# Twelve resident homes for expert weight pieces in place of ten, in a hybrid attention / RWKV-7 / HGRN2 / MoE step

## The chip, the cores and the metric

The kernel runs on one core of one Trainium2 chip. A core has a matrix engine (PE, with its weight loads in a row of their own, PEld), a vector engine (DVE), a scalar engine (ACT), GpSimd (POOL) and SyncE (SP). SP, ACT and POOL start DMA transfers, and sixteen DMA engines of the core carry them all. The metric is the device time of one execution in microseconds (us); lower is better. Everything is float32.

## What is computed

One layer of a diffusion trunk on two streams of 128 tokens (prompt and sample), width 1024. The part that fills most of the time is the mixture of experts, 32 of them, of which each token takes four:

```python
h = rms_norm(x, p['norm_mix_g']) * (1.0 + scale1) + shift1          # scale, shift, gate from c @ w_mod
mix, new_cache = token_mixers(h, p, lb, cache)                      # attention | RWKV-7 | HGRN2
x = x + gate1 * (mix @ p['w_out'])
h = rms_norm(x, p['norm_ffn_g']) * (1.0 + scale2) + shift2
...
logits = (h @ p['router_w']) + p['router_b']
top_logit, top_idx = lax.top_k(logits, TOP_K)                       # 4 of 32
gates = jax.nn.softmax(top_logit, axis=-1)
...
gu = xblk @ p['moe_w_gu'][e] + p['moe_b_gu'][e]                     # 1024 -> 2048, for each expert e
glu, lin = gu[:, :EXPERT_FF], gu[:, EXPERT_FF:]
act = glu * jax.nn.sigmoid(SWIGLU_ALPHA * glu) * (lin + 1.0)        # after clamping both to +-7
y = act @ p['moe_w_down'][e] + p['moe_b_down'][e]                   # 1024 -> 1024
...
x = x + gate2 * moe(h)
```

A last RMSNorm follows on both streams. The kernel reads the weights of all 32 experts once, 402.7 MB of the 459 MB that the kernel moves.

## The kernel before, in words

**Stages.** A front stage multiplies the condition vectors with `w_mod` and the tokens with `w_in`; its weights come through a ring of six slots (the table `FRONT`). Then the three mixers run: many small matmuls, with DVE and ACT between them. Then comes the output projection (`project_out`), the router, and 32 experts one after the other.

**Pieces and homes.** An expert's weights are six pieces of 2,048 KB, four of the up projection (`moe_w_gu`, pieces 0 to 3) and two of the down projection (`moe_w_down`, pieces 4 and 5): 192 pieces in all. A *home* is a region of 16 KB in each of the 128 partitions that holds one piece. There are `NHOME` = 10 of them: the six ring slots, and four regions that the mixers use as scratch before (a part of the constants, two halves of `low`, the end of `rows`). Piece k, counted over all experts, goes to home k modulo `NHOME` (`place`).

**Who waits for whom.** SP issues all loads of pieces, in the order of its program. The first ten (`expert_load` lines 451 to 481) stand there by hand, each behind a wait for the mixer, projection or router step that last uses the region; the loads of rows that the residual and the second norm need (`spread`, and `x` once more at 454) stand among them. From the eleventh on, `batch_loads` waits for `home_used` of the home, which PE raises when it has used the piece that lies there. PE (`expert`, from line 1280) waits for `home_full` of each piece. For one expert it does the bias rows (1280), 64 matmuls of the up projection (1300), the gather of the next expert's rows (1242), the scatter of the last one's result (1258), transposes (1250), and 32 matmuls of the down projection (1323). DVE and ACT work on 128 x 512 tiles between them (lines 2253 to 2267, 1678 to 1691). The loop over experts has two of them ahead (`HEAD`) and `ROUND` = 5 in its body, so that homes are known by number inside the body.

**POOL's loads.** POOL issues small loads: nineteen parameter and state loads in a row (525 to 543, `kk` first), then, once the ring slot of `("mod", 3)` is full, the constants (547) and the router's weights (548). PE waits for these two, by `mixer_in` and `const_in`, in `rw_gates(0)` (line 654), ahead of matmuls L662 and L667.
Of the kernel before, what the change touches and what calls it, by code (L numbers as in the profile page):

```python
# [22 lines left out]
P = 128  # L23
D = 1024
# [25 lines left out]
NPIECE, NHOME, HEAD, ROUND = 6, 10, 2, 5  # L50
# [10 lines left out]
def layout(items):  # L61
# [9 lines left out]
    ("ident", P), ("earlier", P), ("ones", P), ("iota", (NBATCH + 1) * P), ("iota_e", NE),  # L71
    ("cent0", P), ("excl0", P), ("cent1", P), ("excl1", P), ("halves0", 2), ("halves1", 2),
    ("hg0", 6 * P), ("hg1", 6 * P), ("after0", P), ("after1", P), ("eye", DH),
    ("merge", 6 * 3 * DH), ("diag0", DH), ("diag1", DH), ("tri", 4 * DH), ("cos", 32), ("sin", 32), ("rest", 124)])
MIXER = CONST["cent0"][0]
assert CONST_W - MIXER == SLOT
# [6 lines left out]
def constants():  # L83
# [39 lines left out]
    io = np.stack([np.concatenate([np.arange(CAP), np.arange(CAP)]) + b * CAP for b in range(NBATCH + 1)])  # L123
    put("iota", np.broadcast_to(io[None], (P, NBATCH + 1, P)))
# [58 lines left out]
def build(nc, a):  # L183
    jobs = psum_jobs()
    with ExitStack() as ctx:
# [12 lines left out]
        const = sb("const_sb", [P, CONST_W])  # L198
# [41 lines left out]
        def slots(lo, hi):  # L240
# [46 lines left out]
        moe = carve(flat, [("xe", 512), ("xeT", 512), ("glu", 512), ("sig", 512), ("lin", 512), ("act", 512),  # L287
                           ("actT", 512), ("y", 512)])
        moe.update(carve(mod_sb[:, :, :].rearrange("p g n -> p (g n)"), [("hot", 2 * CAP), ("hotg", 2 * P), ("scat", 2 * P), ("rest", 3 * P), ("bias", 512)]))
        b_down_sb = moe["actT"]  # L290
        y = [moe["y"], x_flat[:, D:D + 512]]
        bias_q = moe["bias"][0:97:32]
        gate_t = gateT_sb[:, :]
# [20 lines left out]
        home = [ring[:, j, :] for j in range(NSLOT)]  # L314
        home += [const[:, MIXER:MIXER + SLOT], low[:, 0:SLOT], rows[:, 2 * IN_W + 2 * D - SLOT:], low[:, SLOT:]]
        home_full = ring_full + [sem(f"home_full{j}") for j in range(NSLOT, NHOME)]
        home_used = ring_used + [sem(f"home_used{j}") for j in range(NSLOT, NHOME)]
# [7 lines left out]
        def landed(slot, lap):  # L325

            return 16 * (lap + 1) + (16 * FRONT_ROUNDS[slot] if slot < NSLOT else 0)
# [67 lines left out]
        def _(sp):  # L395
# [49 lines left out]
            spread(scale2[0], 4 * D, 0, "mod2_in")  # L445
            sp.wait_ge(sem("at_done"), 1)
            sp.wait_ge(sem("cache_out"), 32)
            ring_load(4, w_out[:, 0:4, :])
            sp.wait_ge(sem("hg_qL"), 8)
            sp.wait_ge(sem("hg_out"), 16)  # L450
            expert_load(0, 0, 0)
            sp.wait_ge(full[jobs["rw_y", 1] % ROT], jobs["rw_y", 1] // ROT + 1)
            for s, name in enumerate(("x_prompt", "x_sample")):
                sp.dma_start(x[:, s, :], a[name][0]).then_inc(sem("x_again"), 16)
# [10 lines left out]
            after(sp, "mixT", 1, 1)  # L465
            expert_load(1, 2, 8)
            sp.wait_ge(sem("out_upper"), 1)
            expert_load(0, 3, 3)
            sp.wait_ge(full[jobs["out", 1, 1] % ROT], jobs["out", 1, 1] // ROT + 1)
            expert_load(0, 4, 4)  # L470
# [3 lines left out]
            for s in range(2):  # L474
                for half in range(2):
                    lo = 5 * D + 512 * half
                    sp.dma_start(gate2[part64(half), s, :], rows_dram[s, lo:lo + 512].unsqueeze(0).to_broadcast([DH, 512])) \
                        .then_inc(sem("gate2_in"), 16)
            expert_load(1, 1, 7)
            sp.wait_ge(sem("gate_ready"), 1)  # L480
            expert_load(1, 3, 9)
# [21 lines left out]
            sp.dma_start(fin_g, a["final_norm_g"].unsqueeze(0).to_broadcast([P, D])).then_inc(sem("fin_in"), 16)  # L503
# [9 lines left out]
        def _(pool):  # L513
# [33 lines left out]
            pool.dma_start(const[:, P:], a["constants"][:, P:]).then_inc(sem("const_in"), 16)  # L547
            pool.dma_start(router_w[:, :, :], a["router_w"][0].rearrange("(c p) e -> p c e", p=P)).then_inc(sem("mixer_in"), 16)
# [15 lines left out]
            pool.dma_start(bias_dram, router_row).then_inc(sem("router_row_out"), 16)  # L564
            pool.wait_ge(sem("router_row_out"), 16)
# [28 lines left out]
            biases(0)  # L594
# [13 lines left out]
        def _(pe):  # L608
# [575 lines left out]
            def keep_busy(n):  # L1184

                for _ in range(n):
                    pe.matmul(bank[7][:, :], ident, C("iota")[:, 0:512], start=True, stop=True)
# [48 lines left out]
            def gather(first=False):  # L1236

                for s in range(2):
                    if first:
                        pe.wait_ge(sem("h2"), s + 1)  # L1240
                    for half in range(2):
                        mm = pe.matmul(b_misc[CAP * half:CAP * half + CAP, :], moe["hot"][:, CAP * s:CAP * s + CAP],  # L1242
# [19 lines left out]
            def set_sums():  # L1262
# [466 lines left out]
        def _(dve):  # L1729
# [415 lines left out]
            dve.wait_ge(sem("x_again"), 32)  # L2145
# [4 lines left out]
            def one_hot(e, b):  # L2150

                for s in range(2):
                    ins = ts(moe["hot"][:, CAP * s:CAP * s + CAP], cut(C("iota"), b * P, CAP), cut(pos[:, s, :], e, 1), None,
                             ALU.is_equal)
                ins.then_inc(sem("hot_ready"), 1)

            def one_hot_gated(e, b):
                for s in range(2):
                    ins = ts(moe["hotg"][:, P * s:P * s + P], cut(C("iota"), b * P, P), cut(pos[:, s, :], e, 1),
# [51 lines left out]
            dve.wait_ge(sem("router_add_in"), 16)  # L2211
# [8 lines left out]
            one_hot(0, 0)  # L2220
# [19 lines left out]
            def expert(n, e, b, e_next, b_next, first, turns, batch, more=0):  # L2240

                dve.wait_ge(sem("xe_full"), n + 1)
                one_hot(e_next, b_next)
                one_hot_gated(e, b)
                if isinstance(n, int) and n == 0:
                    dve.wait_ge(sem("gate2_in"), 16 * 4)
                    dve.wait_ge(sem("b_down_in"), 16 * 2)
                    for s in range(2):
                        tt(y[s], b_down_sb, gate2[:, s, :], ALU.mult).then_inc(sem("b_down_gated"), 1)

# [18 lines left out]
            dve.wait_ge(sem("gateT_zero"), 1)  # L2269
# [4 lines left out]
            for e in range(HEAD):  # L2274
                expert(e, e, 0, e + 1, 0, NPIECE * e, 0, 0)
            with dve.Fori(0, ROUNDS - 1) as g:
                for i in range(ROUND):
                    e = g * ROUND + (HEAD + i)
                    expert(e, e, 0, g * ROUND + (HEAD + i + 1), 0, NPIECE * (HEAD + i), g * TURNS, 0)
            for i in range(ROUND):  # L2280
                n = NE - ROUND + i
                expert(n, n, 0, (n + 1) % NE, (n + 1) // NE, NPIECE * (HEAD + i), (ROUNDS - 1) * TURNS, 0)
# [65 lines left out]
```

## Time and profile before

| what | value |
| --- | --- |
| time of the runs | 1223.33, 1225.85, 1229.00 us; median 1225.85 |
| the profiled execution | 1224.61 us, span 1222.9 us, granted PE clock 0.995 |
| busy in the span | PE 1151.1 us (94%), PEld 462.0 (38%), DVE 330.8 (27%), ACT 213.4 (17%), POOL 44.5 (4%) |
| DMA | 459.15 MB, mean 375 GB/s; SP's queue fills 87.7% of the sixteen engines' time |
| chain that ended last | PE 63%, DMA 29%, DVE 5% of the span |
| loads of pieces | 192 of 2,048 KB; from issue to landing 32.5 to 36.3 us (medians by region) |

How to read it: busy times are shares of the whole span, over stages with different limits, so what a change is worth is read in its stage. The chain that ended last goes back from the last instruction, at each step to whatever released it. A DMA has two times, the issue by its queue and its landing; in between it may stand behind others. PE's 94% does not say that PE is the limit: while it waits for a piece it idles only briefly each time.

### The profile page before, as it was taken

How to read it: one execution, taken by the hardware profiler on the slowest of the kernel's cores; microseconds unless marked ns; L12 is line 12 of the kernel's file. 1: busy time of each engine (PE TensorE's matmuls, PEld its weight loads, DVE VectorE, ACT ScalarE, POOL GpSimd, SP SyncE). 2: the span in 40 equal slices, each digit the busy share in tenths (PEclk: the TensorE clock that was granted, in tenths of full speed). 3: DMA queues.
4: the chain of work that ended last, by engine and by line, in shares of the span. 5: the costliest groups of instructions: out<-in, count | busy, mean ns of one | idle time of the engine just before them, and what ended most of it. 6: DMA issues, size and time to landing. Idle time of an engine off the chain costs nothing.

```text
span 1222.9 us, 17186 instructions
## 1 busy us (share of the span) xinstructions
PE 1151.1 (94%) x7144; PEld 462.0 (38%) x7144; DVE 330.8 (27%) x681; ACT 213.4 (17%) x381; POOL 44.5 (4%) x77
## 2 busy tenths in 40 slices
PE   4999989889999999999999999999999999999996
PEld 0435578755333333333333333333333333333332
DVE  1204777744211112221121111221111121111112
ACT  1212264422111111111111111111111111111112
POOL 0300200000000000000000000000000000000000
PEclk9999999999999999999999999999999999999999
DMA  9999000389999999999999999999999999999994
GB/s 373 315 366 401 10 2 17 139 331 400 427 427 429 429 430 429 430 430 430 431 429 430 430 429 431 430 430 431 430 430 430 430 431 428 431 429 430 430 431 205
DMA packets 44430, 459.15 MB, mean 375 GB/s; under 512 B 5269, under 2 KB 7485, under 8 KB 16609
## 3 DMA queue, kind: packets, MB, share of 16 engines
q1 hardware_dynamic: 41328, 451.46, 87.7%
q0 software_dynamic: 2576, 5.93, 1.8%
q10 hardware_dynamic: 480, 1.13, 0.2%
q8 instruction: 33, 0.54, 0.2%
q14 instruction: 13, 0.10, 0.0%
HBM read 457.02 MB, written 1.47 MB: 375 GB/s over the span
## 4 chain that ended last, share of the span: by engine, by line
PE 63%; DMA 29%; DVE 5%; issue 1%; ACT 1%; SPq 0%; DVEq 0%; ACTq 0%
PE bank L1300 23%; PE bank L1323 15%; DMA param_sb<-in_moe_w_gu_dram 14%; DMA ring<-in_moe_w_gu_dram 10%; PE bank L647 5%; DMA ring<-in_w_mod_dram 4%; PE bank L1258 4%; PE bank L1242 4%; PE bank L1057 2%; PE bank L1280 2%; DVE proj L2262 1%; PE bank L1250 1%; DMA ring<-in_w_in_dram 1%; PE bank L622 1%; PE bank L767 1%
## 5 line engine op out<-in xcount | busy, mean ns | idle before, releaser
L1300 PE MATMUL bank<-ring,proj 128*64 128x512 f32 x1216 | 270.6, 598 | 8.8 <-DMA ring<-in_moe_w_gu_dram 8.7
L1300 PEld LDWEIGHTS bank<-ring,proj 128*64 128x64 f32 x1216 | 84.7, 137 | 192.4 <-issue 171.5
L1323 PE MATMUL bank<-ring,proj 128*64 128x512 f32 x640 | 146.2, 598 | 7.0 <-DVE proj L2262 7.0
L2253 DVE TENSOR_SCALAR proj<-bank 128x512 f32<-128x512 f32 x32 | 22.1, 692 | 430.3 <-PE bank L1300 430.3
L1686 ACT ACTIVATE proj<-proj 128x512 f32<-128x512 f32 x32 | 20.2, 630 | 580.6 <-DVE proj L2253 580.6
L1300 PE MATMUL bank<-param_sb,proj 128*64 128x512 f32 x416 | 94.0, 594 | 6.7 <-DMA param_sb<-in_moe_w_gu_dram 6.7
L2267 DVE TENSOR_TENSOR proj<-bank,x_res 128x512 f32<-128x512 f32 x32 | 22.1, 691 | 247.7 <-PE bank L1323 247.7
L647 PE MATMUL bank<-ring,param_sb 128*128 128x512 f32 (+2 forms) x224 | 88.4, 550 | 0.1
L1323 PEld LDWEIGHTS bank<-ring,proj 128*64 128x64 f32 x640 | 42.9, 136 | 82.2 <-issue 78.3
L1242 PE MATMUL bank<-h_nat,mod_sb 128*64 128x512 f32 x264 | 62.5, 593 | 0.2
L647 PEld LDWEIGHTS bank<-ring,param_sb 128*128 128x128 f32 x224 | 41.7, 190 | 43.7 <-issue 37.6
L1300 PEld LDWEIGHTS bank<-param_sb,proj 128*64 128x64 f32 x416 | 29.3, 137 | 68.0 <-issue 56.0
L584 POOL DMA_DIRECT2D mod_sb<-in_moe_b_gu_dram x32 | 18.5, 579 | 869.8 <-PE bank L1280 869.8
L1300 PE MATMUL bank<-const_sb,proj 128*64 128x512 f32 x208 | 47.3, 596 | 0.1
L1300 PE MATMUL bank<-proj 128*64 128x512 f32 x208 | 47.3, 596 | 0.0
L1323 PE MATMUL bank<-param_sb,proj 128*64 128x512 f32 x192 | 43.8, 598 | 0.0
L1250 PEld LDWEIGHTS bank<-const_sb,proj 128*128 128x128 f32 x260 | 33.9, 210 | 25.8 <-DVE proj L2260 24.3
L1686 ACT ACT_TABLE_LOAD x32 | 41.1, 1283 | 0.6
L1250 PE MATMUL bank<-const_sb,proj 128*128 128x128 f32 x260 | 40.2, 297 | 0.7 <-ACT proj L1678 0.7
L622 PE MATMUL bank<-ring 128*32 128x512 f32 x192 | 28.2, 713 | 9.4 <-DMA ring<-in_w_mod_dram 9.1
L1258 PE MATMUL bank<-proj,mod_sb 64*128 64x512 f32 x128 | 36.1, 641 | 0.9 <-DVE proj L2267 0.9
L2262 DVE COPY proj<-bank 128x512 f32<-128x512 f32 x32 | 22.1, 692 | 50.0 <-PE bank L1250 50.0
(366 smaller groups left out, 1005.1 us busy)
## 6 DMA issues: line engine op xcount, KB each, us to landing
ring<-in_moe_w_gu_dram SPq DMA_DIRECT2D x76, 2048.0 KB, 34.4
ring<-in_moe_w_down_dram SPq DMA_DIRECT2D x40, 2048.0 KB, 34.9
param_sb<-in_moe_w_gu_dram SPq DMA_DIRECT2D x26, 2048.0 KB, 36.2
const_sb<-in_moe_w_gu_dram SPq DMA_DIRECT2D x13, 2048.0 KB, 36.3
proj<-in_moe_w_gu_dram SPq DMA_DIRECT2D x13, 2048.0 KB, 33.8
ring<-in_w_mod_dram SPq DMA_DIRECT2D x12, 2048.0 KB, 15.2
param_sb<-in_moe_w_down_dram SPq DMA_DIRECT2D x12, 2048.0 KB, 35.6
const_sb<-in_moe_w_down_dram SPq DMA_DIRECT2D x6, 2048.0 KB, 32.5
```

The source lines that it names most:

```text
L622: mm = pe.matmul(b[32 * q:32 * q + 32, :], keep["c_silu"].rearrange("p (c m) -> p c m", m=32)[:, k], ring[:, slot, kc * 2048 + q * 512:kc ...
L647: mm = pe.matmul(b[:, 0:w], hT[:, s, c, :], wv[:, c, :], start=(c == 0), stop=(c == KC - 1))
L1057: mm = pe.matmul(b[part][:, :], hT[:, s, 4 * upper + c, :], wv[:, c, 512 * part:512 * part + 512], start=(upper == 1 and c == 0), stop=(up ...
L1242: mm = pe.matmul(b_misc[CAP * half:CAP * half + CAP, :], moe["hot"][:, CAP * s:CAP * s + CAP], h[:, s, 512 * half:512 * half + 512], start ...
L1250: mm = pe.transpose(out[:, P * c:P * c + P], cols[:, c, :], ident)
L1258: mm = pe.matmul(acc[2 * s + half][:, :], moe["scat"][rows, P * s:P * s + P], y[s][rows, :], start=False, stop=False, skip_group_check=True)
L1280: mm = pe.matmul(b[CAP * half:CAP * half + CAP, :], ones[32 * q:32 * q + 1, 0:CAP], moe["bias"][32 * q:32 * q + 1], start=True, stop=False ...
L1300: mm = pe.matmul(b[CAP * half:CAP * half + CAP, :], xT[:, k % 4, k // 4, :], w[:, 2048 * kc + o + 512 * half:2048 * kc + o + 512 * half + ...
L1323: mm = pe.matmul(b_down[CAP * half:CAP * half + CAP, :], aT[:, k % 4, k // 4, :], w[:, D * kc + 512 * half:D * kc + 512 * half + 512], sta ...
L1686: A(moe["sig"], moe["glu"], ACT.Sigmoid, scale=ALPHA).then_inc(sem("sig_sb"), 1)
L2253: ts(moe["glu"], b_glu[:, :], LIMIT, None, ALU.min).then_inc(sem("glu_sb"), 1)
L2262: dve.tensor_copy(moe["actT"], b_down[:, :]).then_inc(sem("actT_sb"), 1)
```

## The change

The program gets `dynamic_dma_scratch_size=1024` in place of the default, and loop tiles share buffers: `xeT` lies on `xe`, `act` on `lin`, `actT` on `glu`, `gate_t` on `scat`, the bias rows of the down projection on `y[1]`, and both `y` in `x_res`. The tiles that stay and `mod_sb` move behind the constants, the router's weights to the end of `rows`, and the iota constant is one block of 128 columns in place of five (from the second batch on, positions are shifted by 64 instead; with these inputs one batch is enough). The room makes two more homes: a new buffer `spare`, which nothing else uses, and the first half of `rows` in two homes in place of one at its end. `NHOME` is 12, `ROUND` 6. The loads by hand are rewritten in the order of use.

```diff
-NPIECE, NHOME, HEAD, ROUND = 6, 10, 2, 5
+NPIECE, NHOME, HEAD, ROUND = 6, 12, 2, 6
...
+        spare = sb("spare", [P, SLOT])
...
-        scale2, shift2 = [mod_sb[:, 0:2, :].rearrange("p g n -> p (g n)"), flat[:, RR:RR + D]], h
-        LAST = 3
-        fin_g = ring[:, LAST, 0:D]
+        scale2, shift2 = [mod_sb[:, 0:2, :].rearrange("p g n -> p (g n)"), param[:, PARAM["w0"][0]:PARAM["w0"][0] + D]], h
+        LAST = 0
+        fin_g = spare[:, 0:D]
...
-        home = [ring[:, j, :] for j in range(NSLOT)]
-        home += [const[:, MIXER:MIXER + SLOT], low[:, 0:SLOT], rows[:, 2 * IN_W + 2 * D - SLOT:], low[:, SLOT:]]
+        home = [spare[:, :], rows[:, 0:SLOT], ring[:, 0, :], ring[:, 1, :], ring[:, 2, :], ring[:, 5, :],
+                const[:, MIXER:MIXER + SLOT], rows[:, SLOT:2 * SLOT], ring[:, 3, :], ring[:, 4, :], low[:, 0:SLOT], low[:, SLOT:]]
...
+            expert_load(0, 0, 0)
             sp.wait_ge(sem("rows_out"), 64)
             sp.wait_ge(sem("state_out"), 16)
             ring_load(3, w_out[:, 4:8, :])
...
             spread(scale2[0], 4 * D, 0, "mod2_in")
+            sp.wait_ge(sem("rw_bias"), 4)
+            spread(scale2[1], 4 * D, 1, "mod2_in")
             sp.wait_ge(sem("at_done"), 1)
             sp.wait_ge(sem("cache_out"), 32)
             ring_load(4, w_out[:, 0:4, :])
+            sp.wait_ge(sem("hg_out"), 16)
+            sp.wait_ge(sem("mixed"), 1)
+            expert_load(0, 1, 1)
             sp.wait_ge(sem("hg_qL"), 8)
-            sp.wait_ge(sem("hg_out"), 16)
-            expert_load(0, 0, 0)
+            expert_load(0, 2, 2)
...
             sp.wait_ge(sem("hg_done"), 1)
-            expert_load(0, 1, 1)
+            expert_load(0, 3, 3)
             sp.wait_ge(sem("mixed"), 2)
-            spread(scale2[1], 4 * D, 1, "mod2_in")
-            expert_load(0, 2, 2)
+            expert_load(0, 4, 4)
             expert_load(0, 5, 5)
             expert_load(1, 0, 6)
...
-            expert_load(1, 1, 7)
+            expert_load(1, 4, 10)
             sp.wait_ge(sem("gate_ready"), 1)
-            expert_load(1, 3, 9)
+            expert_load(1, 5, 11)
...
-            pool.dma_start(const[:, P:], a["constants"][:, P:]).then_inc(sem("const_in"), 16)
-            pool.dma_start(router_w[:, :, :], a["router_w"][0].rearrange("(c p) e -> p c e", p=P)).then_inc(sem("mixer_in"), 16)
+            pool.dma_start(const[:, P:CONST_W], a["constants"][:, P:]).then_inc(sem("const_in"), 16)
+            for part in range(2):
+                pool.dma_start(router_w[:, 4 * part:4 * part + 4, :], a["router_w"][0].rearrange("(c p) e -> p c e", p=P)[:, 4 * part:4 * part + 4]) \
+                    .then_inc(sem("mixer_in"), 16)
...
-            pool.memset(gate_t, 0.0).then_inc(sem("gateT_zero"), 1)
-            pool.memset(b_down_sb, 0.0).then_inc(sem("b_down_zero"), 1)
-            pool.wait_ge(sem("b_down_zero"), 1)
+            biases(0)
+            pool.wait_ge(sem("x_taken"), 2)
             for half in range(2):
                 pool.dma_start(b_down_sb[DH * half:DH * half + NE], a["moe_b_down"][0][:, 512 * half:512 * half + 512]) \
                     .then_inc(sem("b_down_in"), 16)
-            biases(0)
...
-                    pe.wait_ge(sem("mixer_in"), 16 * 8)
+                    pe.wait_ge(sem("mixer_in"), 16 * 9)
...
-    nc = _bacc.Bacc("TRN2", target_bir_lowering=False, num_devices=1)
+    nc = _bacc.Bacc("TRN2", target_bir_lowering=False, num_devices=1, dynamic_dma_scratch_size=1024)
```

How the change moves SP's loads, first from the rows written to memory (`mod_rows`, before the mixers) to the loads that follow the attention (`at_done`). Before:

```order
L436 DMA mod_rows<-mod_sb 4x512
L398 DMA ring<-in_w_out_dram 128x4x1024 [waits state_out,rows_out]
L413 DMA param_sb<-mod_rows 128x1024 [waits bank_free3]
L413 DMA param_sb<-mod_rows 128x1024
L413 DMA mod_sb<-mod_rows 128x1024 [waits bank_free4]
L398 DMA ring<-in_w_out_dram 128x4x1024 [waits cache_out,at_done]
L409 DMA ring<-in_moe_w_gu_dram 128x4096 [waits hg_out,hg_qL]
L454 DMA x_res<-in_x_prompt_dram 128x1024 [waits bank_full3]
```

And now:

```order
L440 DMA mod_rows<-const_sb 4x512
L413 DMA spare<-in_moe_w_gu_dram 128x4096
L402 DMA ring<-in_w_out_dram 128x4x1024 [waits state_out,rows_out]
L417 DMA param_sb<-mod_rows 128x1024 [waits bank_free3]
L417 DMA param_sb<-mod_rows 128x1024
L417 DMA const_sb<-mod_rows 128x1024 [waits bank_free4]
L417 DMA param_sb<-mod_rows 128x1024 [waits rw_bias]
L402 DMA ring<-in_w_out_dram 128x4x1024 [waits cache_out,at_done]
L413 DMA proj<-in_moe_w_gu_dram 128x4096 [waits mixed,hg_out]
L413 DMA ring<-in_moe_w_gu_dram 128x4096 [waits hg_qL]
L463 DMA x_res<-in_x_prompt_dram 128x1024 [waits bank_full3]
```

One piece now stands ahead of the wait for `state_out`, a second one ahead of the wait for `hg_qL`, and one of the rows of the second norm has come up from behind `mixed`.

On POOL, the loads of constants and router weights at the end of the front stage. Before:

```order
L543 DMA ring<-in_state_hgrn_dram 128x4x64
L547 DMA const_sb<-in_constants_dram 128x5024 [waits ring_full5]
L548 DMA router_w_sb<-in_router_w_dram 128x8x32
L555 COPY h_nat<-const_sb 128x8x64 [waits zeroed,mod_used,const_in]
L557 COPY ring<-const_sb 128x512 x2
```

And now:

```order
L551 DMA ring<-in_state_hgrn_dram 128x4x64
L555 DMA const_sb<-in_constants_dram 128x4512 [waits ring_full5]
L557 DMA proj<-in_router_w_dram 128x4x32 x2
L565 COPY h_nat<-const_sb 128x8x64 [waits zeroed,mod_used,const_in]
L567 COPY ring<-const_sb 128x512 x2
```

The constants are 512 columns narrower (2,256 KB in place of 2,512 KB), and the router's weights come in two loads. On PE, DVE and ACT the order of the work stays; the matmul that keeps PE busy behind the router takes 416 columns in place of 512, the first expert's two products with `gate2` wait for each other, and the loop's body holds six experts.

## Rows read from the trace of the kernel before

**Rows 1.** The page: GB/s that the DMA engines moved, in 40 slices of 30.6 us.

```profile
GB/s 373 315 366 401 10 2 17 139 331 400 427 427 429 429 430 429 430 430 430 431 429 430 430 429 431 430 430 431 430 430 430 430 431 428 431 429 430 430 431 205
```

**Rows 2.** Busy by stretch; the last three columns are granted clock, DMA share, GB/s.

```profile
245.00:252.50 7.50, 6.04 (x195) 5.35 (x192) 1.63 (x5) 3.17 (x9) 0.00 (x0) 1.00 1.02 399
252.50:257.50 5.00, 3.38 (x101) 3.10 (x100) 2.01 (x7) 1.69 (x3) 0.00 (x0) 1.00 0.20 85
257.50:265.00 7.50, 7.44 (x67) 4.13 (x63) 6.63 (x19) 0.41 (x2) 0.00 (x0) 1.00 0.88 333
265.00:300.00 35.00, 34.22 (x129) 18.99 (x128) 13.86 (x35) 7.87 (x18) 2.38 (x5) 1.00 1.01 421
...
330.00:1180.00 850.00, 825.65 (x3910) 279.06 (x3908) 164.71 (x330) 105.45 (x152) 17.36 (x30) 1.00 1.01 430
```

**Rows 3.** The timeline of SP's queue: start, duration of the issues, what.

```profile
114.39 18.11 SPq L436 DMA_DIRECT2D mod_rows<-mod_sb  x4
...
241.18 0.38 SPq L398 DMA_DIRECT2D ring<-in_w_out_dram  x1
245.45 0.33 SPq L409 DMA_DIRECT2D ring<-in_moe_w_gu_dram  x1
...
265.18 0.32 SPq L413 DMA_DIRECT2D proj<-mod_rows  x1
...
300.38 4.49 SPq L409 DMA_DIRECT2D param_sb<-in_moe_w_gu_dram  x2
311.73 3.76 SPq L409 DMA_DIRECT2D ring<-in_moe_w_down_dram  x2
318.77 0.35 SPq L409 DMA_DIRECT2D ring<-in_moe_w_gu_dram  x1
```

**Rows 4.** The chain of waits, second and third expert: start, duration, what.

```profile
335.70 13.88 PE bank L1300 x64
...
363.31 13.88 PE bank L1300 x64
```

**Rows 5.** The chain of waits in the last expert.

```profile
1153.55 41.94 DMA param_sb<-in_moe_w_gu_dram
...
1195.54 3.65 PE bank L1300 x16
```

**Rows 6.** DMA issues: tiles, queue, count, KB each, us from issue to landing.

```profile
ring<-in_w_out_dram SPq DMA_DIRECT2D x1, 2048.0 KB, 8.4
ring<-in_moe_w_gu_dram SPq DMA_DIRECT2D x1, 2048.0 KB, 11.9
const_sb<-in_constants_dram POOLq DMA_DIRECT2D x1, 2512.0 KB, 12.6
router_w_sb<-in_router_w_dram POOLq DMA_DIRECT2D x1, 128.0 KB, 13.5
param_sb<-in_rw_kk_dram POOLq DMA_DIRECT2D x1, 128.0 KB, 5.3
ring<-in_state_hgrn_dram POOLq DMA_DIRECT2D x1, 128.0 KB, 10.7
```

**Rows 7.** The timeline of POOL: first and last of the loads in a row, then two.

```profile
38.02 0.58 POOL L525 DMA_DIRECT2D param_sb<-in_rw_kk_dram  x1 [4.04 <-DMA ring<-in_w_in_dram]
...
48.18 0.77 POOL L543 DMA_DIRECT2D ring<-in_state_hgrn_dram  x1
83.68 0.55 POOL L547 DMA_DIRECT2D const_sb<-in_constants_dram  x1 [34.73 <-DMA ring<-in_w_mod_dram]
84.22 0.90 POOL L548 DMA_DIRECT2D router_w_sb<-in_router_w_dram  x1
```

**Rows 8.** The timeline of PE at the front's end; in brackets idle time before.

```profile
97.97 1.14 PE L662 MATMUL bank<-ring 64*128 64x256 f32 x8
...
100.62 1.92 PE L622 MATMUL bank<-ring 128*32 128x512 f32 x16 [0.88 <-DMA ring<-in_w_mod_dram]
...
115.94 1.92 PE L622 MATMUL bank<-ring 128*32 128x512 f32 x16 [1.98 <-DMA ring<-in_w_mod_dram]
```

More of the change, by code:

```diff
@@ L70 @@
 CONST, CONST_W = layout([
-    ("ident", P), ("earlier", P), ("ones", P), ("iota", (NBATCH + 1) * P), ("iota_e", NE),
-    ("cent0", P), ("excl0", P), ("cent1", P), ("excl1", P), ("halves0", 2), ("halves1", 2),
+    ("ident", P), ("cent0", P), ("excl0", P), ("cent1", P), ("excl1", P), ("halves0", 2), ("halves1", 2),
     ("hg0", 6 * P), ("hg1", 6 * P), ("after0", P), ("after1", P), ("eye", DH),
-    ("merge", 6 * 3 * DH), ("diag0", DH), ("diag1", DH), ("tri", 4 * DH), ("cos", 32), ("sin", 32), ("rest", 124)])
+    ("merge", 6 * 3 * DH), ("diag0", DH), ("diag1", DH), ("tri", 4 * DH), ("cos", 32), ("sin", 32), ("rest", 124),
+    ("iota", P), ("ones", P), ("earlier", P), ("iota_e", NE)])
 MIXER = CONST["cent0"][0]
-assert CONST_W - MIXER == SLOT
+assert CONST["iota"][0] - MIXER == SLOT
 PARAM, PARAM_W = layout([
@@ L122, in constants @@
     put("ones", np.ones((P, P)))
-    io = np.stack([np.concatenate([np.arange(CAP), np.arange(CAP)]) + b * CAP for b in range(NBATCH + 1)])
-    put("iota", np.broadcast_to(io[None], (P, NBATCH + 1, P)))
+    put("iota", np.broadcast_to((np.arange(P) % CAP)[None], (P, P)))
     put("iota_e", np.broadcast_to(np.arange(NE)[None], (P, NE)))
@@ L312, in build @@
         ring_used = [sem(f"ring_used{i}") for i in range(NSLOT)]
-        home = [ring[:, j, :] for j in range(NSLOT)]
-        home += [const[:, MIXER:MIXER + SLOT], low[:, 0:SLOT], rows[:, 2 * IN_W + 2 * D - SLOT:], low[:, SLOT:]]
-        home_full = ring_full + [sem(f"home_full{j}") for j in range(NSLOT, NHOME)]
-        home_used = ring_used + [sem(f"home_used{j}") for j in range(NSLOT, NHOME)]
+        home = [spare[:, :], rows[:, 0:SLOT], ring[:, 0, :], ring[:, 1, :], ring[:, 2, :], ring[:, 5, :],
+                const[:, MIXER:MIXER + SLOT], rows[:, SLOT:2 * SLOT], ring[:, 3, :], ring[:, 4, :], low[:, 0:SLOT], low[:, SLOT:]]
+        ring_of = {2: 0, 3: 1, 4: 2, 5: 5, 8: 3, 9: 4}
+        home_full = [ring_full[ring_of[j]] if j in ring_of else sem(f"home_full{j}") for j in range(NHOME)]
+        home_used = [ring_used[ring_of[j]] if j in ring_of else sem(f"home_used{j}") for j in range(NHOME)]
         uses = [len(range(slot, NPIECE * NE, NHOME)) for slot in range(NHOME)]
@@ L1186, in keep_busy @@
                 for _ in range(n):
-                    pe.matmul(bank[7][:, :], ident, C("iota")[:, 0:512], start=True, stop=True)
+                    pe.matmul(bank[7][:, 0:CONST_W - CONST["iota"][0]], ident, const[:, CONST["iota"][0]:CONST_W], start=True, stop=True)
             def turn_u(s, part):
@@ L1241, in gather @@
                     for half in range(2):
-                        mm = pe.matmul(b_misc[CAP * half:CAP * half + CAP, :], moe["hot"][:, CAP * s:CAP * s + CAP],
+                        mm = pe.matmul(b_misc[CAP * half:CAP * half + CAP, :], hot[s],
                                        h[:, s, 512 * half:512 * half + 512], start=(s == 0), stop=(s == 1),
@@ L2238, in _, with expert @@
             dve.nop().then_inc(sem("scat_sb"), 1)
-            def expert(n, e, b, e_next, b_next, first, turns, batch, more=0):
+            def expert(n, e, e_next, first, turns, batch, more=0, ends=False):
                 dve.wait_ge(sem("xe_full"), n + 1)
-                one_hot(e_next, b_next)
-                one_hot_gated(e, b)
+                if ends:
+                    one_hot_gated(e)
+                    dve.wait_ge(sem("hotg_ready"), n + 1)
+                    ts(pos, pos, float(CAP), None, ALU.subtract).then_inc(sem("pos_moved"), 1)
+                    dve.wait_ge(sem("pos_moved"), batch + 1)
+                    one_hot(e_next)
+                else:
+                    one_hot(e_next)
+                    one_hot_gated(e)
                 if isinstance(n, int) and n == 0:
-                    dve.wait_ge(sem("gate2_in"), 16 * 4)
+                    dve.wait_ge(sem("last_rows_in"), 16 * 4)
                     dve.wait_ge(sem("b_down_in"), 16 * 2)
@@ L2274, in _ @@
             for e in range(HEAD):
-                expert(e, e, 0, e + 1, 0, NPIECE * e, 0, 0)
+                expert(e, e, e + 1, NPIECE * e, 0, 0)
             with dve.Fori(0, ROUNDS - 1) as g:
```

78 lines of the change are left out of this document (40 added, 38 removed).

## The prediction, made before the changed kernel ran

> **What bounds the kernel now.** I read the page's slices first. From slice 11 to slice 39 the DMA engines move 427 to 431 GB/s without a break, while slices 5 to 8 hold 10, 2, 17 and 139 GB/s [rows 1]. So the stream of expert pieces runs at one level for some 850 us, 430 GB/s [rows 2], and ahead of it lies a stretch in which the DMA engines have next to nothing to do. A piece is 2,048 KB, 2.097 MB; at 430 GB/s that is 4.88 us, and 29.3 us for the six pieces of an expert.
>
> Then the pace of PE. In the chain, the up projection of the second expert starts at 335.70 and that of the third at 363.31, with 13.88 us of matmuls each [rows 4]: while all pieces are there, an expert takes PE 27.6 us. PE is faster than the stream by 1.7 us an expert. It starts with a stock of pieces, eats it up, and from then on waits for each piece. The last expert shows the end of that: the chain there hangs on one piece, issued at 1153.55 and in use at 1195.54 [rows 5]. At PE's own pace the last up projection would have ended at 335.70 + 30 x 27.61 + 13.88 = 1177.9; it ended at 1195.54 + 3.65 = 1199.2. So the kernel's end is set by the stream of pieces, and PE has 21.3 us of room. What brings the whole stream forward by some time brings the end forward by as much, up to 21.3 us; what is saved on PE, DVE or ACT in the expert loop saves nothing.
>
> The question is therefore how many bytes the change moves out of the unbroken stretch (from about 257 us on) into time in which the DMA engines are idle.
>
> **The change, term by term.** The sum is made against the profiled execution, 1224.6 us, which lies 1.2 us below the median of the runs.
>
> 1. *The first piece, into `spare`.* SP now issues it behind the four row writes, which end at 114.39 + 18.11 = 132.5 [rows 3]. There the DMA engines are idle [rows 1], and nothing waits for it before the experts. Moved out of the stream: -4.88 us.
>
> 2. *A second piece ahead of `hg_qL`.* At 241.18 the second half of `w_out` is issued, at 245.45 the first piece [rows 3]. Now two pieces go there, one right behind `w_out` (both of its waits were met before: `mixed` precedes `at_done` in DVE's program) and one at 245.45. From 252.5 to 257.5 the DMA share is 0.20, from 257.5 to 265 it is 0.88 [rows 2]: idle 4.0 + 0.9 = 4.9 us, one piece. The loads of `x` and of the shift rows now stand behind it and come about 1 us later; DVE needs them only behind PE's output projection. -4.88 us; if the 0.88 is not to be filled, -4.0.
>
> 3. *One row of scale moved up.* 512 KB were issued at 265.18 inside the full stretch [rows 2, 3] and go now behind their sister row, in slice 8, where the level is 139 GB/s [rows 1]. Its new wait, `rw_bias`, was met in the front stage; behind it on SP stands only the load of `w_out` that waits for `at_done` anyway. 0.52 MB at 430 GB/s: -1.2 us.
>
> 4. *The queue runs thin when twelve pieces are in.* The thirteenth load waits for the first home that PE frees. That was at 311.73, the first load behind a `home_used` [rows 3]. With nothing ahead of it a piece took 8.4 us from issue to landing [rows 6], so it lands at 320.1 at the earliest. Before, that piece was issued at 318.77 and landed 11.9 us later, 330.7 [rows 3, 6]; 11.0 us earlier would be 319.7. The next three follow at PE's pace, 3.5 us, faster than the stream. +0.5 us, between 0 and 2. The two loads ahead of it are issued at 300.38 and 304.9 as before.
>
> 5. *Two router loads in place of one.* PE waits for all of POOL's loads at 97.97, 0.88 us ahead of a wait for `w_mod`; at 115.94 it has another 1.98 us of slack [rows 8]. The router load landed at 84.22 + 13.54 = 97.7, just in time [rows 6, 7]. Before, POOL issued nineteen loads in a row at 0.5 to 0.8 us each and waited for none [rows 7]. The descriptor room is now a sixteenth, and the diff splits this load in the same step. If both halves go at once, nothing is late, and 256 KB fewer constants give up to 0.6 us back: -0.6. If the second half has to wait for the first: constants 12.6 x 2256/2512 = 11.3 us, landing 95.0, first half 0.7 us behind them, 95.7, and the second takes 5.3 to 10.7 us from issue to landing [rows 6], most of POOL's loads about 6. I take 102: the split tells that room is short, and POOL's row of loads tells what one costs under load. PE's `w_mod` step then starts at 102 + 1.8 = 103.8 in place of 100.62, and after the slack of 1.98 the mixers start 1.2 us late; with 10.7 us, 5.8 us late. The next `w_mod` load is issued 3 us later, but stands behind another one anyway. All that follows the mixers moves with it, the pieces too, except the first. +1.2 us, between -0.6 and +5.8.
>
> Edits that I cost at nothing: shared tiles (PE, DVE and ACT keep their order; what covers a longer wait is PE's room of 21.3 us, of which some 10 stay); `b_down` loaded behind `x_taken` (DVE waits there for `gate2` too, issued at the same time, and both are needed only when the first up projection is done); the loop's body of six experts; the last row of gains, still last in the queue.
>
> Sum: -4.88 - 4.88 - 1.2 + 0.5 + 1.2 = -9.3 us, so 1215.3 us. With the best ends (-4.88 - 4.88 - 1.2 - 0.6) 1213.0, with the worst (-4.88 - 4.0 - 1.2 + 2 + 5.8) 1222.3.
>
> [...]
>
> **The rivals.**
>
> *A, the forecast*: both pieces and the row move, the router's second half costs 0 to 3 us. 1212.5 to 1217.5.
>
> *B, the router's second half comes later*, at 105 to 107, because the constants and two `w_mod` pieces share the DMA engines with it. For it: the old router load took 13.5 us there [rows 6]. Against it: most of that was the constants ahead of it. The mixers start 4 to 6 us late: 1218 to 1221.
>
> *C, the homes are full too early.* All twelve pieces are in by about 314, and a load waits for PE at 311.73, and again where the first expert's down pieces have to be used before their homes can be filled. If PE's first expert is slower or a piece takes 10 us from issue, 3 to 4 us of DMA time are lost for good, or the second piece's gap is not filled: 1217.5 to 1220.
>
> *D, slower: POOL's descriptor room is so short that its nineteen loads go one by one.* Each takes 5.3 us or more from issue to landing [rows 6]. At 6 us each they would end at 38 + 114 = 152 in place of 49; the constants are issued then in place of 83.68, PE stands at 97.97 until about 171 and everything moves by some 70 us: about 1284. It decides once the constants go out 16 us late, at 100: fewer than two loads at a time. Two at a time (end at 95) would leave no net change. [...]
>
> *E, the change doesn't do what it says*: the stream's level falls, or the first piece waits, and the end stays within 3 us of before.
>
> **How the numbers follow.** A has 0.60, B 0.17, C 0.14, D 0.05, E 0.04. Predicted is A's sum, 1215.3. The range 1212 to 1221 takes in A, B and C and leaves out D and E and some noise (the runs of before spread over 5.7 us). A measurement of this kernel can tell about 0.5% from no change, 6.1 us: below 1219.7 is faster, above 1232.0 slower. A, most of C and half of B are faster: 0.81; the rest of B and C and E the same: 0.14; D slower: 0.05.
>
> **What would show it.** In the trace after: a piece issued at about 133; two between 241 and 246; DMA share near 1 from 245 on; the landing of the twelfth piece near 314; POOL's rows from 38 on spread out, with waits, and its second router load near 96; L662 near 102 and `w_mod`'s L622 near 104 and 117; PE at 27.6 us an expert for some six experts longer (11 us at 1.7 us an expert); the last up-projection piece in use near 1186. The prediction is wrong if the stream starts earlier and its level falls below 429, if PE waits with the homes full, or if the mixers start more than 3 us late.

## The result and the profile after

The changed kernel takes 1221.76 us (median; 1218.68 to 1227.45), the kernel before 1225.02 us (1223.25 to 1229.00) on the same chip: ratio 0.9976, 95% interval 0.9965 to 0.9987. That is 3.3 us in place of the 9.3 forecast, and outside the range. The profiled execution took 1221.34 us, span 1219.7 us, against 1224.61 and 1222.9.

The page's slices, GB/s, of 30.5 us each:

```profile
GB/s 370 324 364 393 79 2 10 147 399 394 406 428 426 426 426 429 426 429 427 427 428 428 427 427 428 428 427 429 426 430 426 429 429 427 426 430 427 427 428 189
```

Slice 9, counted from 1 as the prediction does, is now at 399, where it was at 331 [rows 1]: the stream starts earlier. From slice 12 on nearly all figures lie at 426 to 429, where they lay at 429 to 431. By stretch (granted clock, DMA share and GB/s at the end of a row):

```profile
252.50:257.50 5.00, 3.03 (x91) 2.62 (x87) 1.20 (x4) 2.31 (x4) 0.00 (x0) 1.00 1.03 436
257.50:265.00 7.50, 7.44 (x97) 4.84 (x96) 6.34 (x19) 0.41 (x2) 0.00 (x0) 1.00 0.93 325
265.00:300.00 35.00, 34.22 (x126) 18.76 (x126) 14.85 (x36) 7.81 (x18) 1.31 (x3) 1.00 1.00 424
300.00:305.00 5.00, 3.97 (x18) 1.38 (x17) 3.69 (x13) 0.60 (x1) 0.34 (x1) 1.00 0.88 252
...
310.00:315.00 5.00, 5.00 (x24) 1.63 (x22) 0.00 (x0) 0.00 (x0) 0.00 (x0) 0.91 0.95 362
330.00:1180.00 850.00, 829.55 (x3938) 280.33 (x3934) 165.67 (x332) 106.38 (x152) 17.40 (x30) 1.00 1.01 428
```

The gap at 252.5 to 257.5, share 0.20 before [rows 2], is full. The long stretch moves 428 GB/s in place of 430, at the same DMA share of 1.01: the engines are as busy as before and carry less.

SP's queue (start, duration of the issues, what), and under it the landings of the first and of the thirteenth piece, which both go to `spare`:

```profile
132.23 0.44 SPq L413 DMA_DIRECT2D spare<-in_moe_w_gu_dram  x1
...
215.18 0.46 SPq L417 DMA_DIRECT2D param_sb<-mod_rows  x1
242.04 0.38 SPq L402 DMA_DIRECT2D ring<-in_w_out_dram  x1
242.52 0.45 SPq L413 DMA_DIRECT2D proj<-in_moe_w_gu_dram  x1
246.38 0.33 SPq L413 DMA_DIRECT2D ring<-in_moe_w_gu_dram  x1
...
312.92 0.35 SPq L413 DMA_DIRECT2D spare<-in_moe_w_gu_dram  x1
```

```profile
spare<-in_moe_w_gu_dram SPq DMA_DIRECT2D x1, 2048.0 KB, 7.6
...
spare<-in_moe_w_gu_dram SPq DMA_DIRECT2D x1, 2048.0 KB, 9.9
```

All three moves are there. The thirteenth piece lands at 312.92 + 9.9 = 322.8; before it was 318.77 + 11.9 = 330.7 [rows 3, 6]. So 7.9 us are won there.

The chain of waits: the last whole expert at PE's own pace, then the last expert.

```profile
888.86 13.88 PE bank L1308 x64
...
1137.12 49.99 DMA ring<-in_moe_w_gu_dram
1187.16 3.65 PE bank L1308 x16
1190.81 1.20 another core or an unknown queue
1192.06 3.65 PE bank L1308 x16
```

PE keeps its pace until 888.86 + 13.88 and waits for pieces from then on. Before, its last whole expert stood at 777.89, so it now keeps its pace for four experts longer, where the prediction had some six. The last up-projection piece is in use at 1192.06 (the 1.20 us ahead of it are PE's wait for that piece; the chain does not name its queue), before at 1195.54 [rows 5]: 3.5 us. Of the 7.9 us won at the thirteenth piece, 4.4 are gone by the last. They go in the stream itself, some 177 pieces at 0.025 us each.

### The profile page after: what moved, and what is told of

Its sections match the earlier page's. It is cut to its first block, busy times and chain, and to the rows that moved or that the text cites. A ratio compares the mean times of both kernels' runs of the same rounds, so it can differ in the third digit from the quotient of the medians.

```text
span 1219.7 us, 17160 instructions
## 1 busy us (share of the span) xinstructions
PE 1151.0 (94%) x7144; PEld 463.6 (38%) x7144; DVE 331.4 (27%) x682; ACT 213.3 (17%) x381; POOL 44.4 (4%) x76
## 4 chain that ended last, share of the span: by engine, by line
PE 74%; DMA 14%; DVE 5%; SPq 4%; issue 2%; ACT 1%; another core or an unknown queue 0%; DVEq 0%; ACTq 0%
PE bank L1308 29%; PE bank L1331 15%; DMA ring<-in_moe_w_gu_dram 12%; PE bank L655 7%; SPq L413 4%; PE bank L1266 4%; PE bank L1250 4%; PE bank L1065 2%; PE bank L1288 2%; DMA ring<-in_w_mod_dram 2%; DVE const_sb L2277 1%; PE bank L630 1%; PE bank L1258 1%; PE bank L643 1%; PE bank L775 1%
## 5 line engine op out<-in xcount | busy, mean ns | idle before, releaser
L1308 PE MATMUL bank<-ring,proj 128*64 128x512 f32 x1024 | 227.8, 594 | 12.7 <-DMA ring<-in_moe_w_gu_dram 12.0
L1308 PEld LDWEIGHTS bank<-ring,proj 128*64 128x64 f32 x1024 | 71.8, 137 | 164.8 <-issue 135.1
L1331 PE MATMUL bank<-param_sb,const_sb 128*64 128x512 f32 x512 | 116.9, 598 | 4.8 <-DVE const_sb L2277 4.8
L1331 PE MATMUL bank<-ring,const_sb 128*64 128x512 f32 x512 | 116.9, 598 | 4.8 <-DVE const_sb L2277 4.8
L1308 PE MATMUL bank<-proj 128*64 128x512 f32 x512 | 115.3, 592 | 0.0
L2282 DVE TENSOR_TENSOR x_res<-bank,x_res 128x512 f32<-128x512 f32 x64 | 41.2, 686 | 246.7 <-PE bank L1331 246.7
L1308 PEld LDWEIGHTS bank<-proj 128*64 128x64 f32 x512 | 36.8, 137 | 73.1 <-issue 73.1
L1266 PE MATMUL bank<-x_res,const_sb 64*128 64x512 f32 x256 | 63.6, 615 | 0.9 <-DVE x_res L2282 0.9
L1250 PE MATMUL bank<-h_nat,const_sb 128*64 128x512 f32 x264 | 62.5, 593 | 0.3 <-DVE const_sb L2161 0.2
L1308 PE MATMUL bank<-spare,proj 128*64 128x512 f32 x256 | 60.2, 613 | 0.0
```

Source lines behind the costliest of these rows:

```text
L1250: mm = pe.matmul(b_misc[CAP * half:CAP * half + CAP, :], hot[s], h[:, s, 512 * half:512 * half + 512], start=(s == 0), stop=(s == 1), skip ...
L1266: mm = pe.matmul(acc[2 * s + half][:, :], moe["scat"][rows, P * s:P * s + P], y[s][rows, :], start=False, stop=False, skip_group_check=True)
L1308: mm = pe.matmul(b[CAP * half:CAP * half + CAP, :], xT[:, k % 4, k // 4, :], w[:, 2048 * kc + o + 512 * half:2048 * kc + o + 512 * half + ...
L1331: mm = pe.matmul(b_down[CAP * half:CAP * half + CAP, :], aT[:, k % 4, k // 4, :], w[:, D * kc + 512 * half:D * kc + 512 * half + 512], sta ...
L2282: tt(y[s], b_down[:, :], gate2[:, s, :], ALU.mult).then_inc(sem(("y_sb", "y1_sb")[s]), 1)
```

## Where the stream loses its level

The windows below are cut at landings: of `before`, in turn, the six pieces that go to the ring and the four that go elsewhere; of the changed kernel, twice all twelve homes in two halves of six pieces. The second column is the window's width. Before:

```profile
609.96:639.35 29.39, 29.01 (x144) 9.73 (x140) 6.11 (x13) 3.49 (x5) 0.58 (x1) 1.00 1.01 429
639.35:658.73 19.38, 19.08 (x94) 6.87 (x91) 4.87 (x11) 1.55 (x3) 0.58 (x1) 1.00 1.01 431
658.73:688.13 29.40, 29.10 (x140) 9.99 (x142) 5.49 (x11) 3.77 (x6) 0.57 (x1) 1.00 1.01 429
688.13:707.58 19.45, 19.45 (x96) 6.19 (x94) 2.12 (x6) 1.67 (x2) 0.58 (x1) 1.00 1.01 432
707.58:736.97 29.39, 29.09 (x140) 9.92 (x138) 6.02 (x12) 3.49 (x5) 0.58 (x1) 1.00 1.01 429
736.97:756.34 19.37, 19.00 (x94) 6.65 (x92) 4.96 (x11) 3.49 (x5) 0.58 (x1) 1.00 1.01 431
```

After:

```profile
672.35:701.95 29.60, 29.30 (x142) 9.98 (x140) 5.49 (x11) 3.49 (x5) 0.58 (x1) 1.00 1.01 427
701.95:731.26 29.31, 29.00 (x140) 9.91 (x138) 5.50 (x11) 3.49 (x5) 0.59 (x1) 1.00 1.01 427
731.26:760.68 29.42, 29.12 (x141) 9.91 (x139) 5.49 (x11) 3.49 (x5) 0.58 (x1) 1.00 1.01 428
760.68:790.10 29.42, 29.12 (x142) 10.01 (x140) 5.49 (x11) 3.49 (x5) 0.59 (x1) 1.00 1.01 428
```

Before, a piece to the ring took 29.39 / 6 = 4.90 us, one to the other four homes 19.38 / 4 = 4.84 to 4.86. After, the halves give 4.89 to 4.93 us a piece, although four of the six pieces of one half go to `proj`, `param_sb` and the constants. The sum of the windows gives a mean of 146.38 / 30 = 4.879 us before and 117.75 / 24 = 4.906 after.

What sets the two kinds apart is the address in the partition (in bytes, worked out from the two programs):

| home | before | past a multiple of 256 | after | past a multiple of 256 |
| --- | --- | --- | --- | --- |
| ring, first of six | 16,512 | 128 | 1,152 | 128 |
| in the constants | 119,040 | 0 | 99,968 | 128 |
| `param_sb`, first of two | 135,424 | 0 | 127,872 | 128 |
| `proj` (one before, two after) | 185,600 | 0 | 160,640 | 128 |
| `spare` | - | - | 195,456 | 128 |

The ring starts 15,360 bytes lower, at 1,152 in place of 16,512: 16 KB less 1 KB, the descriptor room of the two programs. That is a multiple of 256, and the ring stays odd in this sense. Before, `iota_e` (32 columns, 128 bytes) stood ahead of `MIXER` and made up for the ring's 128, for the home in the constants and for the tiles behind them. Now it stands behind that home, which so loses it; and the router's constants (96 columns, 384 bytes), which have moved behind it, put the tiles that follow off the multiple again. All twelve homes stand 128 past.

## The experiments

Theory *address*: a piece costs 4.90 us where its home starts off a multiple of 256 bytes, 4.84 to 4.86 on one. Rivals: something else in the change slows the stream (the small descriptor room, the shared tiles, the order of homes), or the loss comes from the handover to freed homes or from the front.

**The changed kernel once more.**

> The changed kernel once more, so that the others of this call stand beside it on one chip. 0.27% under the kernel before, about 1221.8 us.

1221.59 us, ratio to before 0.9971 (0.9959 to 0.9983). The gain and the level (427 GB/s) repeat.

**Only the addresses**: 128 bytes ahead of the ring, and `small` eight columns shorter, so that it fits.

```diff
+        sb("shift", [P, 32])
         ring = sb("ring", [P, NSLOT, SLOT])
...
-        small = sb("small", [P, 256])
+        small = sb("small", [P, 248])
```

> The changed kernel with 128 bytes left free ahead of the ring, so that all twelve homes begin at a multiple of 256 bytes; now all twelve begin 128 bytes past one, while in the kernel before the four homes outside the ring began at one and the six in the ring did not. Theory 'address': a piece that begins at a multiple takes 4.84 us of the stream, as the four homes outside the ring took before, in place of 4.90; 177 pieces by 0.06 us bring the last ones some 10 us forward: about 1211 us, level 433 GB/s. Rival 'twelve homes': the level fell because more loads stand in the queue at once; then nothing changes, 1221.8 us and 428 GB/s.

1211.27 us, ratio 0.9902 (0.9887 to 0.9916): by the medians 13.7 us faster than before and 10.3 faster than the changed kernel in the same comparison (8.5 by the two ratios). No instruction was added, left out or moved. The long stretch, then three windows of six pieces each:

```profile
330.00:1180.00 850.00, 835.74 (x3974) 283.86 (x3974) 167.13 (x337) 106.38 (x152) 17.38 (x30) 1.00 1.01 431
```

```profile
695.44:724.62 29.18, 28.88 (x140) 9.88 (x138) 5.49 (x11) 3.49 (x5) 0.59 (x1) 1.00 1.01 432
724.62:753.81 29.19, 28.89 (x140) 9.91 (x138) 5.49 (x11) 3.49 (x5) 0.58 (x1) 1.00 1.01 431
753.81:783.08 29.27, 28.96 (x140) 9.90 (x138) 5.49 (x11) 3.49 (x5) 0.59 (x1) 1.00 1.01 430
```

29.18 / 6 = 4.86 to 29.27 / 6 = 4.88 us a piece, 4.87 over the three windows, in the ring's homes too; the expectation had 4.84 and 433 GB/s. The thirteenth piece is in earlier as well:

```profile
311.45 0.35 SPq L414 DMA_DIRECT2D spare<-in_moe_w_gu_dram  x1
```

```profile
spare<-in_moe_w_gu_dram SPq DMA_DIRECT2D x1, 2048.0 KB, 8.1
```

311.45 + 8.1 = 319.6 in place of 322.8, 3.3 us; the pace brings 177 x (4.906 - 4.869) = 6.5 more, 9.8 in all, and the two profiled executions are 10.1 us apart. So the 1211 that the theory named is met with a smaller step per piece, and with 3.3 us that it did not have. Some of them lie in the front stage, whose weights come through the same ring: PE's last `w_mod` step starts at

```profile
114.03 1.92 PE L631 MATMUL bank<-ring 128*32 128x512 f32 x16
```

and in the five profiles of changed kernels whose homes are off the multiple at 115.31 to 116.35. How much of that the address makes is not shown.

PE now keeps its pace until after 1011 us (in the chain, `997.81 13.88 PE bank L1309 x64` is its last whole expert).

**The kernel before, all ten homes on a multiple of 256**: 128 bytes ahead of the ring and 128 behind it.

```diff
+        sb("shift", [P, 32])
         ring = sb("ring", [P, NSLOT, SLOT])
+        sb("shift2", [P, 32])
         const = sb("const_sb", [P, CONST_W])
```

> The kernel before with 128 bytes free ahead of the ring and 128 behind it, so that all ten homes begin at a multiple of 256 bytes, and nothing else. Theory 'address': the six homes of the ring go from 4.89 to 4.84 us a piece, 0.6 x 180 x 0.055 = 5.9 us: about 1219 us, level near 433 GB/s. Rival 'it is the ring itself, or the order of the homes': no change, 1225 us.

1219.38 us, ratio 0.9965 (0.9953 to 0.9977). By the medians that is 5.6 us, by the ratio 4.3: without any of the change's moves, the two pads bring about as much as the whole change or more (the intervals overlap). The stretch, then a window of the ring's six pieces and one of the other four:

```profile
330.00:1180.00 850.00, 825.87 (x3914) 278.72 (x3912) 165.75 (x332) 104.70 (x150) 17.36 (x30) 1.00 1.01 431
```

```profile
607.51:636.70 29.19, 28.80 (x144) 9.77 (x138) 6.99 (x17) 3.49 (x5) 0.81 (x2) 1.00 1.01 431
636.70:656.13 19.43, 19.13 (x94) 6.91 (x92) 3.61 (x6) 1.82 (x3) 0.35 (x1) 1.00 1.01 431
```

The ring's pieces go from 4.90 to 4.87 us, and those of the other four homes take 4.86 here and up to 4.89 in other windows, against 4.84 to 4.86 before. Eight such windows hold 40 pieces in 194.62 us, 4.866 each, against 195.17 and 4.879 before: over some 180 pieces 2.4 us, where the expectation had 5.9. The rest of the gain lies ahead of the steady stream, as with the changed kernel: the last `w_mod` step starts at 113.01, against 114.39 to 115.94 in the three profiles with the ring off the multiple, and PE's first expert at 304.13 in place of 306.33. The granted clock differs too, 1.00 from 305 to 310 us against 0.68 in the profile of before; its share in the gain is not shown.

**The kernel before, none of them on one**: the pad behind the ring alone.

> The kernel before with 128 bytes ahead of all tiles behind the ring, so that the four homes that stood at a multiple of 256 bytes now stand 128 bytes past one, as the six of the ring do. Theory 'address': these four go from 4.84 to 4.89 us a piece; 4 of 10 of some 185 pieces by 0.055 us, 4.0 us later, about 1229. Rival 'place' (the four are faster because they are not in the ring's tile): their 4.84 stays and so does the time, about 1225.

1229.82 us, ratio 1.0040 (1.0027 to 1.0053): 4.4 us slower, 4.0 expected by *address*. The pieces now take 4.90 us on average (eight windows, 40 pieces in 196.06 us). Tiles and order are those of before, so the place in another tile isn't what makes the four homes fast.

```profile
330.00:1180.00 850.00, 821.32 (x3884) 276.59 (x3884) 164.73 (x330) 104.48 (x150) 17.38 (x30) 1.00 1.01 428
```

**The changed kernel, 64 bytes in place of 128 ahead of the ring** (all homes 192 past a multiple).

> The changed kernel with 64 bytes ahead of the ring (and the small tile 8 columns shorter), so that all twelve homes stand 192 bytes past a multiple of 256. Theory 'address, by the 256': as the changed kernel, 4.89 to 4.90 us a piece, about 1221.7. Rival 'by a finer step' (a start off 128 bytes costs more than one off 256): above 4.90 a piece, 1223 or more. If only 128 past the multiple is dear: 4.86 and about 1211.

1223.99 us, ratio 0.9994 (0.9978 to 1.0010), and 427 GB/s in the stretch from 330 to 1180. It is no faster than with homes 128 past, as *address* has it; its median lies 2 us above the changed kernel's, with intervals that overlap, so a finer step is neither shown nor excluded.

**The descriptor room alone**, in the kernel before, with the router's load in halves.

```diff
-            pool.dma_start(router_w[:, :, :], a["router_w"][0].rearrange("(c p) e -> p c e", p=P)).then_inc(sem("mixer_in"), 16)
+            for part in range(2):
+                pool.dma_start(router_w[:, 4 * part:4 * part + 4, :], a["router_w"][0].rearrange("(c p) e -> p c e", p=P)[:, 4 * part:4 * part + 4]) \
+                    .then_inc(sem("mixer_in"), 16)
...
+    nc = _bacc.Bacc("TRN2", target_bir_lowering=False, num_devices=1, dynamic_dma_scratch_size=1024)
```

> The kernel before with GpSimd's descriptor scratch at 1 KB and the router load in two halves, as in the change; tiles and homes stay where they were. Theory: the room costs only the front, POOL waits in its row of loads, PE's wait for these loads ends some 2 us later, and after the 2 us of slack ahead of the next weights the mixers and the whole stream come about 1 us later: about 1226, with 4.89 and 4.84 us a piece as before. Rival 'scratch slows the stream' (small rings of descriptors cost the bias loads and the queue something in every expert): the four faster homes lose their 4.84 and the time goes to 1229 or more.

1228.11 us, ratio 1.0022 (1.0011 to 1.0034): 2.7 us slower, where 1 was expected. The stream isn't what pays: it keeps its two kinds of pieces, and 430 GB/s.

```profile
330.00:1180.00 850.00, 824.13 (x3902) 278.15 (x3898) 164.73 (x330) 104.56 (x151) 17.32 (x30) 1.00 1.01 430
```

Where the 2.7 us lie stays open: the profiled execution, 1225.13 us, is among the quickest of its twelve, and in it the mixers and the stream start no later than before.

**The router's halves ahead of the constants**, in the changed kernel.

```diff
+            for part in range(2):
+                pool.dma_start(router_w[:, 4 * part:4 * part + 4, :], a["router_w"][0].rearrange("(c p) e -> p c e", p=P)[:, 4 * part:4 * part + 4]) \
+                    .then_inc(sem("mixer_in"), 16)
             slot, times = FRONT_AT["mod", 3]
             pool.wait_ge(ring_full[slot], 16 * times)
             pool.dma_start(const[:, P:CONST_W], a["constants"][:, P:]).then_inc(sem("const_in"), 16)
-            for part in range(2):
-                pool.dma_start(router_w[:, 4 * part:4 * part + 4, :], a["router_w"][0].rearrange("(c p) e -> p c e", p=P)[:, 4 * part:4 * part + 4]) \
-                    .then_inc(sem("mixer_in"), 16)
```

> The changed kernel with the two halves of the router load moved ahead of the wait for the constants' turn. Theory 'descriptor room': the second half no longer stands behind the constants, PE's L670 starts near 98.0 in place of 100.7, the mixers start 1.0 us earlier and all that follows with them: about 1220.8 us. Rival: the mixers' later start has another cause, and nothing changes.

1222.74 us, ratio 0.9981 (0.9970 to 0.9991): nothing won, the expectation missed. POOL's row of loads has waits of its own, so that the halves leave at 81.50 and 86.25 and push the constants back from 83.33 to 86.99. These land 12.7 us later, at 99.7, and PE goes on at 99.93, where 98.0 was expected: it waits nearly as long as in the changed kernel (100.66), only for another load. In this profile its granted clock is 0.52 from 99.9 to 103.2 us, 1.00 in the changed kernel's, so what was won of the wait was lost again.

**The first piece back in the mixers**, just ahead of the second.

```diff
-            expert_load(0, 0, 0)
             sp.wait_ge(sem("rows_out"), 64)
...
+            expert_load(0, 0, 0)
             expert_load(0, 1, 1)
```

> The changed kernel with its first piece issued again in the mixers, just ahead of the second one, in place of behind the row writes. Theory 'idle time' alone: 4.9 us of bytes go back into the unbroken stretch, about 1226.5. Theory 'handover': the twelfth piece lands 4.9 us later, at 327.7, but the thirteenth waits for the first home at about 313 either way, so the 2.3 us that are lost at the handover with the change go away, and only about 2.6 us are lost: about 1224.3. If the first piece was worth nothing: 1221.7.

1224.32 us, ratio 0.9988 (0.9972 to 1.0004); by the medians 2.6 us above the changed kernel, by the ratios 1.5: nearer to *handover* than to 4.9. The evidence is weaker than the number. The intervals of the two ratios overlap, so that the first piece is worth nothing is not excluded either. And in this profile PE also comes to the experts later: its granted clock was 0.77 from 257.5 to 265 us, against 1.00 and 0.82 in the changed kernel's two profiles, and the first home is free at 314.63, not 312.92 and 313.86.

## Why the prediction missed, by its steps

**Terms 1 to 3 (-11.0)** came as described: a piece issued at 132.23 into idle engines (DMA share 0.01 from 125 to 132 us) and landed 7.6 us later, two pieces at 242.52 and 246.38, the row of scale at 215.18. The gap that term 2 was to fill is full in its first part; in the second the share is 0.93 in place of 0.88 [rows 2], with no more GB/s. By 299 us the DMA engines had moved 74.20 MB, against 70.00 before; with the 0.26 MB of constants that are no longer loaded, that is 10.4 us of stream at 430 GB/s, with the mixers 0.9 us late.

**Term 4, the handover (+0.5)**, was mis-sized. The first home comes free at 312.92, and the piece takes 9.9 us from there, not the 8.4 of [rows 6]; PE's later start had a share in the 312.92. With the mixers' delay the sum asked for 9.3 us at the thirteenth piece, and 7.9 are there: 1.4 us are missing, so the handover cost 1.9 us. The bytes say the same: the lead of 4.20 MB at 299 us is 3.34 MB at 335 us, and 0.86 MB are 2.0 us of stream. From 310 to 315 us the engines moved 362 GB/s; before it was

```profile
310.00:315.00 5.00, 5.00 (x26) 1.62 (x24) 0.00 (x0) 0.00 (x0) 0.00 (x0) 0.98 1.02 424
```

**Term 5, the router in halves (+1.2)**, met its size by luck. That the second half has to wait for the first was the author's estimate: no row of before shows it, nor the 102 and the 1.2 us that follow from it. In the changed kernel the halves go one after the other, the second at 94.56 after 9.92 us of waiting, and PE's wait ends later:

```profile
83.33 0.55 POOL L555 DMA_DIRECT2D const_sb<-in_constants_dram  x1 [9.91 <-DMA ring<-in_w_mod_dram]
83.89 0.75 POOL L557 DMA_DIRECT2D proj<-in_router_w_dram  x1
94.56 0.76 POOL L557 DMA_DIRECT2D proj<-in_router_w_dram  x1 [9.92 <-issue]
```

```profile
100.66 1.14 PE L670 MATMUL bank<-ring 64*128 64x256 f32 x8 [2.69 <-issue]
101.72 0.70 PE L675 MATMUL bank<-ring 128*128 128x256 f32 x2
102.35 1.92 PE L630 MATMUL bank<-ring 128*32 128x512 f32 x16
...
115.61 1.92 PE L630 MATMUL bank<-ring 128*32 128x512 f32 x16
```

`w_mod`'s step is 1.7 us late at 102.35 and 0.3 us early at 115.61, against 115.94 [rows 8]: the slack there took all of it, since its weights came earlier too. So the mechanism cost nothing: the mixers did not start 1.2 us late. PE is late later, by a lower clock. The stretch in the changed kernel, then in the kernel before, then in the kernel before with none of its homes on a multiple:

```profile
222.00:231.00 9.00, 6.39 (x98) 5.63 (x95) 6.93 (x15) 4.12 (x14) 0.00 (x0) 0.81 0.35 126
222.00:231.00 9.00, 6.40 (x131) 5.46 (x128) 6.87 (x15) 5.40 (x17) 0.00 (x0) 1.00 0.09 35
222.00:231.00 9.00, 6.40 (x87) 5.65 (x86) 7.29 (x16) 4.11 (x13) 0.00 (x0) 0.81 0.05 16
```

In the changed kernel's profile the granted clock is 0.81 there, in that of before 1.00. The 64 matmuls that follow a wait of 2.60 us for DVE take 3.36 us, in the profile of before, behind the same 2.60 us, 2.08. PE's first expert starts at 307.36, 1.0 us later than before. The same 0.81 shows in the profiles of three kernels with the mixers of before (descriptor room, all homes on a multiple, none on one), so it isn't the change's. Why the profile of before alone kept 1.00 is open.

**The step that failed most is none of the five, but the price under them**: "at 430 GB/s that is 4.88 us", taken for the changed kernel as read from the one before, so that the sum has no term for a change of the pace. It held for a mixture, six homes at 4.90 us and four at 4.84 to 4.86, which the single figure of 430 GB/s over 850 us didn't show; and the change moved the four. At 177 pieces the difference is the 4.4 us between 7.9 and 3.5. With the 1.4 us of term 4 that is the whole miss: -9.3 + 1.4 + 4.4 = -3.5 us, with term 5's 1.2 us nearly there, but from the clock. The prediction named this mechanism, as rival E and as its first sign of being wrong (a level below 429), and gave it 0.04. The two programs had the cause in them: the change gives all four other homes new places, and moves 128 bytes from ahead of `MIXER` to behind that home.

Why a start off a multiple of 256 bytes makes a piece dearer is not shown: the runs give 4.87 us a piece with all homes on a multiple and 4.90 with none, and nothing in them looks inside a piece.

On the descriptor room: in the changed kernel seven of POOL's loads go out 0.52 to 0.57 us apart, and the eighth is the first to wait.

```profile
41.51 0.54 POOL L541 DMA_DIRECT2D param_sb<-in_rw_gn_g_dram  x1
43.92 0.54 POOL L541 DMA_DIRECT2D param_sb<-in_rw_gn_b_dram  x1 [1.88 <-issue]
```

In the kernel before with the descriptor room at 1 KB the eighth is again the first, after 1.95 us; in the profile of before, with the default of 16 KB, none of the nineteen waits behind the first. That the wait is for room is inferred from these three; the profile names nothing that POOL waits for.

Rival D was far off: the row's last load goes out at 72.64 in place of 48.18, still ahead of the constants' turn at 83.33. Rival C took place in part (the thin handover). B didn't: the router's second half landed 6.0 us after 94.56, at 100.6, not at 105 to 107.

## What to carry to other kernels

Where a stream of weights fills the DMA engines, as here with a share of 1.01, the layout can be a term of the sum: before a price per piece is carried from one kernel to the next, read it by destination, and compare the addresses of the destinations. Here 128 bytes of padding were worth 8.5 to 10.3 us with twelve homes, more than the rearrangement of all buffers and loads, and two such pads 4.3 to 5.6 us with ten; part of either gain lies ahead of the stream, and its cause there is not shown. The best of the kernels run is the change with the pad, 1211.27 us. A mean over a long steady stretch hides such a mixture; a window cut at the landings shows it.

## What the runs showed of the hardware

- A load of 2,048 KB into 128 rows of 16 KB took 4.87 us in a full queue where the rows of all homes start at a multiple of 256 bytes (windows of 4.85 to 4.89), and 4.90 where all start 128 bytes past one (windows of 4.89 to 4.93); with both kinds in turn it was 4.84 to 4.86 and 4.90. The DMA share reads 1.01 in nearly all of these windows. The levels agree: 427 to 428 GB/s with all homes off, 128 or 192 bytes past, 430 mixed, 431 with all on.
- With 1 KB of descriptor room POOL waited 1.9 to 7.2 us five times in its row of nineteen loads and 9.9 us ahead of the router's second half (profile of the changed kernel), and PE had made up by 115.61 us for what that cost it.
- PE's granted clock in the mixers differs from profile to profile: from 222 to 231 us it was 1.00 in that of before, and 0.81 in three others with the same mixers.
